# Last head of a gated delta rule layer: stored outputs and the residual loaded by thirds as each z product ends, early output products from the end of the front on, values scaled by ScalarE in every head

## The edit

It does these things.

1. **Loads by thirds.** SP issues `o_in` and both halves of the residual for one third of the tokens after the z product of that third (`product_full` 94, 95, 96); the samples' states come in the last third. It waits first only for the stored outputs of heads 0 to 3, and for those of heads 4 to 6 later.
2. **Splits by thirds.** `early_part` cuts the four tiles of `o_in` in four parts: all four heads of the first third (128x1408 elements), the same of the second, and two of 128x640. ACT makes the high form of the first before the silu of v, of the second behind it; POOL, and no longer DVE, makes the low forms.
3. **Samples on POOL.** The samples' convolution and the squares move from DVE to POOL, and their silu on ACT ahead of that of v. The rest of their chain moves one level forward.
4. **Early products earlier.** Eight steps stand behind the z products, ahead of level 1; 32 instead of 20 are done when the recurrence begins, and 40 instead of 52 in it.
5. **Turning by PE in the last head.** PE turns the inverse by an identity (`quads(5, 2 * P, ...)`), and ACT copies it, in place of three transposes by DVE.
6. **In every head:** ACT, and no longer DVE, scales the turned v into `v_tok`; the transposes of v and q alternate between banks 7, 3, 6, 4; ACT's wait for the three z products moves from the end of the front to level 5.

```diff
 def early_done(place):
-    if place < 4:
-        return 2 if place > 1 else 0
-    return 3 * place - 7 if place < 10 else min(20 + 52 * (place - 9) // 24, 72)
+    if place < 9:
+        return max(14 + 2 * place, 0) if place > -4 else 0
+    return min(32 + 40 * (place - 9) // 24, 72)
...
+    def early_part(n):
+        ks = slice(0, UW) if n < 2 else slice(2 * n - UW, 2 * n - UW + 2)
+        return ks, slice(CUTS[min(n, 2)], min(CUTS[min(n, 2) + 1], SEQ))
...
-        sp.wait_ge(sem("product_full"), L.next("product_full", 12 * HEADS))
-        sp.wait_ge(sem("head_output_stored"), L.next("head_output_stored", 16 * (HEADS - 1)))
-        for k in range(UW):
-            sp.dma_start(o_in[:, k, 0:SEQ], t["o_heads"][:, k]
...
+        sp.wait_ge(sem("head_output_stored"), L.next("head_output_stored", 16 * UW))
+        for third in range(3):
+            sp.wait_ge(sem("product_full"), L.next("product_full", 1 if third else 12 * HEADS - 2))
+            for n in ((0,), (1,), (2, 3))[third]:
+                ks, cols = early_part(n)
+                sp.dma_start(o_in[:, ks, cols], t["o_heads"][:, ks, cols]
+                ).then_inc(sem(f"tile{n}_landed"), L.add(f"tile{n}_landed", 16))
+            if third == 2:
...
+            for n in range(2):
+                sp.dma_start(x_half[n][:, :, THIRDS[third]], t["x"][:, UW * n:UW * n + UW, THIRDS[third]]
+                ).then_inc(sem(f"x{third}_landed"), L.add(f"x{third}_landed", 16))
...
             keys(1)
+            if last:
+                early_hi(0)
+                act.wait_ge(sem("s_conv_ready"), L.next("s_conv_ready"))
+                act.activation(s_qkv[:], s_qkv[:], ACT.Silu).then_inc(sem("s_silu_ready"), L.add("s_silu_ready"))
             silu(head, 2, slice(0, SEQ))
...
-            for h, b in enumerate((4, 6)):
+            for h, b in enumerate((3, 4)):
                 act.wait_ge(sem(f"bank{b}_full"), L.next(f"bank{b}_full"))
                 act.activation(v_conv[:, halves[h]], psum[:, b], ACT.Square
                 ).then_inc(sem(f"bank{b}_free"), L.add(f"bank{b}_free"))
-            act.wait_ge(sem("bank6_free"), L.value("bank6_free"))
+            act.wait_ge(sem("norms_ready"), L.value("norms_ready"))
+            for h, b in ((1, 6), (0, 7)):
+                act.wait_ge(sem(f"bank{b}_full"), L.next(f"bank{b}_full"))
+                for c in range(4):
+                    done = act.activation(v_tok[:, 4 * h + c], psum[:, b, c * P:(c + 1) * P], ACT.Copy,
+                                          scale=col[:, 2, 4 * h + c:4 * h + c + 1])
+                done.then_inc(sem(f"bank{b}_free"), L.add(f"bank{b}_free"))
...
-            act.wait_ge(sem("product_free"), L.next("product_free", 3))
...
+                if last and level < LEVELS:
+                    act.wait_ge(sem("turned_full"), L.next("turned_full"))
+                    act.activation(turn_of(head).rearrange("p t k n -> p t (k n)"), psum[:, 5:7, 2 * P:], ACT.Copy
+                    ).then_inc(sem("turned_ready"), L.add("turned_ready"))
...
+                if level == 5:
+                    act.wait_ge(sem("product_free"), L.next("product_free", 3))
                     act.activation(s_z[:, head], z_g[:, SEQ:NT], ACT.Copy)...
...
+        def early_low(n):
+            ks, cols = early_part(n)
+            pool.wait_ge(sem("o_hi_ready"), L.next("o_hi_ready"))
+            pool.tensor_tensor(x_lo[:, ks, cols], o_in[:, ks, cols], f(x_hi[:, ks, cols]), ALU.subtract
+            ).then_inc(sem("low_ready"), L.add("low_ready"))
+        samples_conv()
+        early_low(0)
+        samples_squares()
+        for n in range(1, 4):
+            early_low(n)
...
             dense(head, 20, FRONT)
+            if head == HEADS - 1:
+                early(0, early_done(-3))
...
+                if last and level < LEVELS:
+                    quads(5, 2 * P, inv, lambda rows, s, p: ident[rows, rows]).then_inc(sem("turned_full"), ...)
```

More of the change, by code:

```diff
@@ L992, in levels @@
                     split_hi(2 * head + 4 + which, slots_of(head)[which], (part,))
-                if level == 5:
-                    act.activation(s_z[:, head], z_g[:, SEQ:NT], ACT.Copy).then_inc(sem("act_order"), L.add("act_order"))
-                    act.activation(z_g[:, 0:SEQ], z_g[:, 0:SEQ], ACT.Silu).then_inc(sem("z_ready"), L.add("z_ready"))
                 if last and level == 1:
[L997 to L1002, removed]
                     early_hi(2)
                     early_hi(3)
-                if last and level == 6:
+                    samples_norms()
+                if last and level == 5:
                     act.wait_ge(sem("s_rows_full"), L.next("s_rows_full"))
@@ L1673, in gate @@
             return s_gate[:, n].rearrange("p h n -> p (h n)")
[L1675 to L1680, removed]
         def samples_norm():
@@ L1862, in front @@
                 ).then_inc(sem("dve_order"), L.add("dve_order"))
-            v.wait_ge(sem("norms_ready"), L.next("norms_ready"))
-            def values(h, b):
-                v.wait_ge(sem(f"bank{b}_full"), L.next(f"bank{b}_full"))
-                v.tensor_tensor(v_tok[:, hc(h)], psum[:, b].rearrange(four, n=P), b3(col[:, 2, hc(h)], 4), ALU.mult
-                ).then_inc(sem(f"bank{b}_free"), L.add(f"bank{b}_free"))
             v.wait_ge(sem("dve_order"), L.value("dve_order"))
@@ L1880, in front @@
             ).then_inc(sem("blocks_ready"), L.add("blocks_ready"))
-            turned(head)
+            if not last:
+                turned(head)
             if head == 0:
                 v.memset(inv_t[bottom, :, 0:HD], 0.0).then_inc(sem("dve_order"), L.add("dve_order"))
-            skip(4, 6)
+            skip(3, 4, 6, 7)
             take_product(10, head)
@@ L1929, in levels @@
                     ).then_inc(sem("steps_ready"), L.add("steps_ready"))
-                    if level < LEVELS - 1:
+                    if level < LEVELS - 1 and not last:
                         turned(head)
@@ L2002, in recurrence @@
             v.memset(state[:], 0.0).then_inc(sem("state_ready"), L.add("state_ready"))
+            for b in (6, 7):
+                v.wait_ge(sem(f"bank{b}_free"), L.value(f"bank{b}_free"))
             for c in range(CH):
@@ L2665, in early @@
                     pe.wait_ge(sem("raw_free"), L.next("raw_free", 4))
-                    L.skip("product_free", 1)
-                if m < UW:
-                    pe.wait_ge(sem("low_ready"), L.next("low_ready"))
+                if tile == 0 and k == 0:
+                    pe.wait_ge(sem("low_ready"), L.next("low_ready", 1 if third < 2 else 2))
                 if n == 16 and k == 0:
@@ L2768, in quads @@
                         s = r ^ c
-                        done = mm(psum[out, bank + s, cols], lhs[rows, s, p], rhs[rows, s, p], start=True, stop=True,
+                        done = mm(psum[out, bank + s, cols], lhs[rows, s, p], rhs(rows, s, p), start=True, stop=True,
                                   tile_position=(r * HD, c * HD))
@@ L2805, in levels @@
                 dense(head, at_step, at_step + 2)
-                if last and level == 2:
+                if last and level == 1:
                     samples_sums()
```

130 lines of the change are left out of this document (64 added, 66 removed).

## What the kernel has to compute

```python
proj = h @ w_in                                  # q, k, v, z per head
conv = sum(ext[:, j:j + L] * w_conv[j] for j in range(CONV_W))
qkv_c = silu(conv)
k = l2norm(...);  v = qkv_c[..., 2 * KEY_W_A:]
lower = where(strict, (k * beta) @ k.T * decay, 0)
T = triangular_solve(eye + lower, eye)           # per chunk: the levels
# per chunk, in sequence: v_new, o, and the state S
o = o * rsqrt(mean(o * o) + EPS) * g_norm * silu(z)
x = x + o.reshape(...) @ w_out                   # the output product
```

## Baseline

| | |
|---|---|
| median of the runs | 2600.6 us |
| the profiled execution | 2599.95 us, its span 2598.0 us |
| PE busy | 2518.5 us, 97% of the span |
| DVE, ACT, POOL busy | 1609.8, 926.3, 470.3 us |
| the delta rule stage | the heads are some 76 us apart, from about 66 to 710 us of the span |
| granted TensorE clock, whole span | 0.993 |

### Its profile

The page is one execution under the profiler, slowest core; times in us unless marked ns, Lnnn a source line. Parts: engine busy times, 40 slices in busy tenths (PEclk is TensorE's granted clock), DMA queues, the critical chain, the costliest instruction groups (busy, mean ns, idle before and its releaser), DMA issues.

```text
span 2598.0 us, 50850 instructions
## 1 busy us (share of the span) xinstructions
PE 2518.5 (97%) x21548; PEld 2406.0 (93%) x21548; DVE 1609.8 (62%) x3179; ACT 926.3 (36%) x1944; POOL 470.3 (18%) x392
## 2 busy tenths in 40 slices
PE   7999999997899999999999999999999999999998
PEld 7889999886799999999999998886899999999997
DVE  7778777778774555555554734657755555555545
ACT  5444444343541222332232413446522223322322
POOL 0111001110000343234320000004103332343200
PEclk9999999998999999999999999999999999999999
DMA  3111011134511111111111324426211111111111
GB/s 146 58 51 43 24 46 43 50 132 173 177 50 41 50 50 50 49 50 50 52 48 58 116 67 129 119 78 191 73 41 49 50 50 49 50 49 50 49 42 66
DMA packets 86553, 182.28 MB, mean 70 GB/s; under 512 B 21937, under 2 KB 49769, under 8 KB 85609
## 3 DMA queue, kind: packets, MB, share of 16 engines
q1 hardware_dynamic: 77321, 166.78, 19.9%
q10 hardware_dynamic: 9008, 12.26, 1.5%
HBM read 147.98 MB, written 36.27 MB: 71 GB/s over the span
## 4 chain that ended last, share of the span: by engine, by line
PE 69%; DVE 6%; ACT 1%; DMA 1%; issue 1%; POOL 1%; DVEq 0%; SPq 0%; ACTq 0%; POOLq 0%
PE psum L2924 7%; PE psum L2922 7%; PE psum L2923 7%; PE psum L2951 6%; PE psum L2952 6%; PE psum L2953 6%; PE psum L2506 5%; PE psum L2507 5%; PE psum L2508 5%; PE psum L2532 2%; PE psum L3041 2%; PE psum L3043 1%; PE psum L3042 1%; PE psum L3096 1%; PE psum L3118 1%
## 5 line engine op out<-in xcount | busy, mean ns | idle before, releaser
L2951 PE MATMUL psum<-c_hi,d_hi 128*128 128x258 f32 x1344 | 380.4, 283 | 3.4 <-DVE x L2103 1.7
L2952 PE MATMUL psum<-c_lo,d_hi 128*128 128x258 f32 x1344 | 379.9, 283 | 0.0
L2953 PE MATMUL psum<-c_hi,d_lo 128*128 128x258 f32 x1344 | 379.7, 283 | 0.0
L1344 POOL TENSOR_TENSOR d_lo<-d_raw,d_hi 128x1024 fp32r<-128x1024 f32 x96 | 206.9, 2178 | 609.2 <-ACT d_hi L1115 609.2
L2580 PE MATMUL psum<-x_hi,w_hi 128*128 128x352 f32 (+1 forms) x768 | 272.0, 354 | 2.4 <-DVE pre L1525 2.4
L2951 PEld LDWEIGHTS psum<-c_hi,d_hi 128*128 128x128 f32 x1344 | 254.3, 189 | 4.4 <-DVE x L2103 2.1
L2953 PEld LDWEIGHTS psum<-c_hi,d_lo 128*128 128x128 f32 x1344 | 254.3, 189 | 0.0
L2952 PEld LDWEIGHTS psum<-c_lo,d_hi 128*128 128x128 f32 x1344 | 253.9, 189 | 0.0
L2924 PE MATMUL psum<-x_hi,t_lo 128*128 128x258 f32 x896 | 253.5, 283 | 0.0
L2924 PE MATMUL psum<-x_hi_b,t_lo 128*128 128x258 f32 x896 | 253.5, 283 | 0.0
L2922 PE MATMUL psum<-x_hi_b,t_hi 128*128 128x258 f32 x896 | 252.8, 282 | 0.0
(11 more groups left out here) (424 smaller groups left out, 6572.2 us busy)
## 6 DMA issues: line engine op xcount, KB each, us to landing
w_raw<-in_w SPq DMA_DIRECT2D x86, 512.0 KB, 4.0
t_raw<-in_w_up SPq DMA_DIRECT2D x56, 512.0 KB, 3.5
d_raw<-in_w_quad SPq DMA_DIRECT2D x48, 512.0 KB, 3.6
q_tile<-scratch_q SPq DMA_DIRECT2D x24, 256.0 KB, 3.2
scratch_att<-o_out ACTq DMA_DIRECT2D x32, 132.0 KB, 2.9
x<-in_x SPq DMA_DIRECT2D x8, 516.0 KB, 8.4
s_state<-in_s_rec_in SPq DMA_DIRECT2D x2, 2048.0 KB, 14.9
out_s_rec<-s_state SPq DMA_DIRECT2D x8, 512.0 KB, 5.5
```

What stands on the lines that cost most here:

```text
L1344: pool.tensor_tensor(d_lo[:, d % 3, part], d_raw[:, d % 3, part], f(d_hi[:, d % 2, part]), ALU.subtract).then_inc(sem("quad_ready"), L.add ...
L2951: mm(out, whi, uhi, start=p in (1, 5, 2) and kk == 0, stop=False, skip_group_check=True)
L2952: mm(out, whi, ulo, start=False, stop=False, skip_group_check=True)
L2953: done = mm(out, wlo, uhi, start=False, stop=kk == 1, skip_group_check=True)
```

## Measured

The kernel now needs 0.77% less time.

The changed kernel takes 2582.6 us (median of four runs, 2581.3 to 2584.4) against 2602.6 us for the kernel before on the same chip (2600.1 to 2604.8). The ratio is 0.9923, 95% interval 0.9907 to 0.9939: faster by 0.8%. A second set of six runs gave 2582.6 again (2579.3 to 2588.8) and 0.9926 (0.9913 to 0.9940). The forecast was 2581.

A forecast was written before the change was run, and what follows sets the result against it. PE, busy 97% of the span, was taken as the bound, so only its idle time or low clock counted. 12.5 + 5.2 (last head) + 3 (recurrence) - 1 (clock) = 19.7 us gave 2581, range 2571 to 2591.

The forecast's parts named there:

- Heads 0 to 6, 12.5: PE's waits around levels 1 and 2 go: 11.3 us in heads 1 to 6 plus 1.2 in head 0.
- Last head's work, 9.5 earlier: From end of z to the recurrence, 42 us in place of 51.5, before the lock's cost.
- the lock, 4.3: Last head: DVE stands while POOL's two-input instructions hold the shared port; 4.3 us lost, bounds 0 to 8.
- Rival 1: Last head: POOL's parts fall where DVE reads PSUM, so the lock misses the path; 2576 us, chance 0.17.
- The first part, 2.6: Last head: POOL's first low part makes DVE's last tap of v 2.8 us late; 2.6 lost.
- The second part, 1.7: Last head: POOL's second low part delays DVE's preparation of the inverse by 1.6 to 2.5 us; 1.7 shows.
- bank 1, 0.3: Last head: PE idles 0.3 us for bank 1 after the first early product.
- The clock, 1.0: Last head: idle times much the same but longer work between them, so a low clock costs 1.0 us.
- Idle time in the levels: Last head: 1.0 us at level 1, 0.5 to 0.9 in each of five half levels, 1.3 at level 6.
- The recurrence, 3: Last head: fewer steps and no first-rank wait, but DVE's state updates set the pace; 3 us less, bounds 1 to 5.8.
- the last tap "longer than 3 us": Sign in the last head: DVE's last tap of v exceeds 3 us beside a POOL instruction of 3.1.
- PE's wait for the silu, "near 2.8": Sign in the last head: PE waits near 2.8 us for the silu of v.

The follow-up runs named there:

- e6: Changed kernel with ScalarE writing plain copies in place of POOL's first two low parts, the subtraction left out: 2575.9 us, ratio 0.9901.
- e7: Changed kernel with POOL's later low parts of o_in, from the second on, held back to level 1's products: 2578.7 us, ratio 0.9912.
- e5: Changed kernel with the last head's second z product taken, freeing bank 1, ahead of the two diagonal copies: 2577.7 us, ratio 0.9912.
- e1: Changed kernel with ScalarE's wait for the three z products back ahead of level 1 in heads 0 to 6: 2587.3 us, ratio 0.9941.
- e2: Changed kernel with the v_tok products back on DVE and ScalarE's eight copies left out: 2589.4 us, ratio 0.9949.
- e4: Changed kernel with each low part on POOL cut by k into four instructions, two for the last third: 2579.5 us, ratio 0.9910.
- c2: Changed kernel with ranks loaded before head outputs, bank 1 freed before the copies, POOL's first low part behind v's last tap, others behind level 1's products: 2576.4 us.
- c3: As c2, with six instead of eight early product steps behind z and two more in the recurrence's first place: 2576.1 us, ratio 0.9903.
- c4: As c3, with ScalarE's last two high parts of o_in moved to level 3 and POOL's later low parts behind its products: 2576.8 us.

## Afterwards

### Why the prediction was right

The sum was 19.7; the first profile is 17.1 shorter than that of before, the second 20.8, the median 20.0. The mechanisms that it names are the ones that the runs show; several sizes were off, in both directions. By its steps:

- **Heads 0 to 6, 12.5.** Measured 11.3 and 12.4. Mechanism right: both waits went, they add, ACT's copies were covered (2.17, near the 2.25 reckoned from the keys). Three waits were counted at nothing. In both profiles PE waits 0.57 for the silu of v in head 4, where it waited 0.21, and 0.80 and 1.06 in head 0 for DVE's subtraction L1948, the one that the sum gave 0.2 of slack. The third is in the first profile alone, in head 2, where a mask of DVE took 2.01 for 0.69 beside POOL's split of the next head's weights, which starts at 248.45:

```profile
249.38 2.01 DVE L1931 TENSOR_TENSOR pair<-pair,lvl 128x512 f32<-128x512 f32 x1
...
252.17 0.69 PE L2788 MATMUL psum<-pair 64*64 64x64 f32 x32 [1.00 <-DVE pair L1948]
```

Heads are 73.7 to 74.8 apart.

- **Last head's work, 9.5 earlier, and the lock, 4.3.** From its first transposes to the recurrence it is 4.7 and 5.9 shorter. The term for this stretch was 9.5 - 4.3 - 1.0 (clock) = 4.2. Without POOL's two parts it is 10.6 shorter (e6), against 9.5, so those two parts and the clock cost 4.7 to 5.9, against 5.3. Rival 1 (the lock misses the path) is out; its time, 2576, is what e6 measured when the lock was taken away (2575.9).
- **The clock before.** Much of the 9.5 is clock. In the levels before, 48.9 us, PE stood idle for 14.5 and the mean granted clock was 0.76; now it stands idle for 3.3 in 36.3 at 0.97, and for 3.4 in 35.4 at 1.00.
- **The first part, 2.6: too high.** The tap was reckoned 2.8 late. It was 1.4 late and PE waited 1.4 more, because ACT released the part at 598.2, 1.8 ahead of the tap, and not just ahead of it. The convolution cost DVE 0.8 in one operation and 0.2 in another, near the 1.1; PE paid 0.47 of it, in a wait for DVE's L1839 that the kernel before doesn't have.
- **The second part, 1.7, and bank 1, 0.3: too low.** Together 2.0, and "up to 2.8" where the prediction speaks of the clock. It was 2.81. The bank alone was right: 0.41 and 0.42 where the copies are free (e6, e7). The second part cost DVE 2.4, within the 1.6 to 2.5 reckoned, and all of it reached PE, not 1.7, because DVE frees bank 1 behind everything that it prepares. e5 shows this: with the bank freed first, the 2.81 goes although the copies take 3.79.
- **The clock, 1.0: too low.** It fell with that wait, for 6.1 us in the first profile: 1.9 on four steps and some 0.8 on quads, 2.7 in all. In the second it cost 1.5. In e5, without the wait, it stays whole.
- **Idle time in the levels: too high.** About 5.7 was followed, and 3.3 and 3.4 stood there. This and the tap outweigh bank 1 and the clock in the second profile, and about cancel them in the first.
- **The recurrence, 3.** 1.3 in the first profile, 3.6 in the second. The wait for the first rank went, but "the second rank is late instead, by 1.5" didn't come: it waits 0.69 and 0.72, as it did before (0.68). What was late in the first profile, by 1.68, was the third rank.

So the time came out within 2 us partly by errors that cancel, which is luck: of the signs that the prediction gave, the last tap "longer than 3 us" was 2.68, and PE's wait for the silu, "near 2.8", was 1.60. Its largest term, the heads, was no luck: it was read from waits that stood in one order of time, and e1 and e2 show both.

### What to carry to other kernels

Read a wait to its far end: the instruction named as releaser may itself stand behind a wait for something that nobody needs yet; moving that one wait gave 0.9 to 1.0 us a head here, as much as taking work off the other engine. Before POOL gets two-input work, look at which DVE operations will run beside it, and put it beside those that read PSUM, or later. And free a bank before the long preparation rather than behind it: PE then has work while the preparation is late.

### What the runs showed of the hardware that was not expected

- DVE's copy of 64x512 floats from SBUF to SBUF, one input only, is held up by POOL just as two-input operations are: 3.28 and 3.79 for a pair that takes 0.88. The 32 by 32 block transpose (0.71 in e4) and operations with one input in PSUM (0.41 in c2) are not. The Trainium skill has this in "SBUF — State Buffer", the list on the engine side: the shared port pair goes to a DVE instruction with two SBUF inputs or in a two-port mode, and is held for the whole instruction. The two-input operations, and those that are free, agree with it by these numbers; that the copy runs in a two-port mode no run here shows, only that it waits like one.
- POOL is a little slower than the rows of before suggested: 1408 elements of two inputs took 3.20 to 3.38 and not the 3.1 reckoned from the earlier trace rows, and four pieces of 352 that share with DVE 4.78.
- The lock reaches into heads 0 to 6 as well, where POOL splits weights: the mask of 2.01 in head 2 is the same stall, and it cost PE 1.00.
- In one execution a DMA issue on SP's queue took 2.05 in place of 0.4, the rank issued next was 1.7 late, and the recurrence took 54.2 in place of 51.9: a single profile can carry 2 us that the kernel doesn't owe.
- PE can stand idle inside a group of matmuls that has no wait in it: 1.55 in c3 and 1.33 in c4, behind the same matmul. The profile calls it "issue" and shows no cause.
